# The two plain MLP steps as one block of four row tiles, lower k tiles first, and the rounded copies of the second norm on ScalarE

### Which function is being tuned?

```
x   = x + g1[:, None] * mix
h2  = rms_norm(x, norm2_g[layer]) * (1 + sc2[:, None]) + sh2[:, None]
ff  = (jax.nn.silu(h2 @ w_gate[layer]) * (h2 @ w_up[layer])) @ w_down[layer]
x   = x + g2[:, None] * ff
return rms_norm(x, final_g)
```

### What was edited?

The two plain steps become one block of four output tiles: gate 0, up 0, gate 1, up 1. Their lower rows are loaded first (`LOW_ROWS`) and all four are multiplied in half width, for token half 0 and then 1, into the banks P0, P1, T0 and S0. The upper rows (`HIGH_ROWS`) come next: tiles 0 and 1 in turns by `PAIR2`, then tile 2, then tile 3, all in full width. Upper rows go into weight slots 0, 1, 5 and 1 (`LATE_GU_SLOT`). On ScalarE and VectorE the splits of the first two upper rows move ahead of part 8 of h2; the third follows part 11 (on VectorE it follows `make_t(0)`), the fourth comes after `make_t(1)`, the first product and one `t_low`. The two Silus and products read P0 and P1, then T0 and S0; product sets wait for them one by one. T1's part 0 is rounded later, since slot 5 lies in T1. `BY_COPY` shrinks to part 0: of the other eleven parts ScalarE writes both the rounded and the unrounded value.

```diff
...
-        BY_COPY = (0, 2, 3, 5, 6, 11)
+        BY_COPY = (0,)
...
         T_DONE = 8
-        T_PARTS = ((0, 3), (0, 2), (0, 1), (0, 0), (1, 3), (1, 2), (1, 1), (1, 0))
+        T_PARTS = ((0, 3), (0, 2), (0, 1), (1, 3), (1, 2), (1, 1), (0, 0), (1, 0))
         DONE = KT - 2
...
         PAIR_SRC = (0, 2, 1, 3)
+        LOW_ROWS, HIGH_ROWS = (0, 2, 4, 6), (1, 3, 5, 7)
+        LATE_GU_SLOT = (0, 1, 5, 1)
         PAIR_MIX = [(0, 0), (0, 1), (1, 0), (1, 1)] + PAIR1[4:]
...
                 sp.wait_ge(lo_done, MLP0 + (-3, -2, -1, 2)[j])
-                load(j, w_gu[PAIR_SRC[j]], PW)
-
-            with sp.Fori(1, NPL) as f:
-                for j in range(4):
-                    sp.wait_ge(lo_done, 4 * f + (MLP0 + j - 3))
-                    load(j, w_gu[bass.ds(4 * f + j, 1)].rearrange("a p n -> (a p) n"), PW)
+                load(j, w_gu[LOW_ROWS[j]], PW)
+
+            for j in range(4):
+                sp.wait_ge(lo_done, MLP0 + j + 1)
+                load(j, w_gu[HIGH_ROWS[j]], PW)
...
+            four = (Pb[0], Pb[1], Tb[0], Sb[0])
             for th in range(2):
                 for k in range(HALF):
-                    if (th, k) == (0, 2):
+                    if (th, k) == (0, 1):
                         sum_half(1)
...
                         pe.wait_ge(mlp_ready, th * HALF // 2 + k // 2 + 1)
-                    for b, what in enumerate(("first", "second")):
+                    for b, what in enumerate(("first", "second", "third", "fourth")):
                         if (th, k) == (0, 0):
-                            pe.wait_ge(lo_done, MLP0 + b)
-                        mm = half_tile(Pb[b], ENTRY[what][0], k, th, th == 0 and k == 0, False)
+                            pe.wait_ge(lo_done, MLP0 + (0, 1, 3, 4)[b])
+                            if b == 2:
+                                pe.wait_ge(x_new, KT - 1)
+                        mm = half_tile(four[b], ENTRY[what][0], k, th, th == 0 and k == 0, False)
                         if (th, k) == (1, HALF - 1):
...
             seen = set()
-            for b, k in PAIR2:
+            for b, k in PAIR2 + [(b, k) for b in (2, 3) for k in range(HALF, KT)]:
                 if b not in seen:
-                    pe.wait_ge(lo_done, MLP0 + b + 3)
+                    pe.wait_ge(lo_done, MLP0 + 5 + b)
                     seen.add(b)
...
                     pe.wait_ge(mlp_ready, HALF + (k - HALF) // 2 + 1)
-                mm = whole_tile(Pb[b], ENTRY[("third", "fourth")[b]][0], k, k == KT - 1)
+                mm = whole_tile(four[b], LATE_GU_SLOT[b], k, k == KT - 1)
                 if k == KT - 1:
                     mm.then_inc(used, 1)
-            with pe.Fori(1, NPL) as f:
-                for g in range(2):
-                    pe.wait_ge(f_made if g else gated, f)
-                    for h in range(2):
-                        piece(4 * f + (MLP0 + 2 * g + h), h, Pb[g], H_hi, H_lo, half_kts(h), KT - 1)
...
             def product_set(f, first=False):
-                pe.wait_ge(gated, NPL) if first else pe.wait_ge(c11_made, nth(f) - 1)
+                pe.wait_ge(gated, 1) if first else pe.wait_ge(c11_made, nth(f) - 1)
                 form(f, "A11", Pb[0], B11, reopen=True)
                 if first:
-                    pe.wait_ge(f_made, NPL)
+                    pe.wait_ge(f_made, 1)
                     pe.wait_ge(t_lo, 2)
...
                 else:
+                    pe.wait_ge(gated, 2)
                     pe.wait_ge(t_lo, 4)
...
                 else:
+                    pe.wait_ge(f_made, 2)
                     pe.wait_ge(t_lo, 8)
...
             half_root(1)
-            for j in range(3, 12):
+            for j in range(3, HALF):
                 h2_parts(j)
-            def split_gu(f, j, slot_free=2):
-                split(MLP0 + 4 * f + j, j % 2, j, landings(j, f + GRP0), slot_free=slot_free)
+            def split_gu(j, free):
+                split(MLP0 + 4 + j, LATE_GU_SLOT[j], j, landings(j, 1 + GRP0), slot_free=MLP0 + 5 + j - free)
+
+            split_gu(0, MLP0 - 1)
+            split_gu(1, MLP0)
+            for j in range(HALF, 12):
+                h2_parts(j)
...
-            split_gu(1, 0, 4)
-            act.wait_ge(used, MLP0 + 3)
-            act.activation(gate, Pb[0][:, :], ACT.Silu).then_inc(gated, 1)
-            split_gu(1, 1)
+            split_gu(2, MLP0 + 4)
             for v, i in T_PARTS[0:3]:
                 t_high_part(v, i)
-            split_gu(1, 2)
+            act.wait_ge(used, MLP0 + 5)
+            act.activation(gate, Pb[0][:, :], ACT.Silu).then_inc(gated, 1)
+            split_gu(3, MLP0 + 6)
             for v, i in T_PARTS[3:6]:
                 t_high_part(v, i)
-            split_gu(1, 3)
+            act.wait_ge(used, MLP0 + 7)
+            act.wait_ge(f_made, 1)
+            act.activation(gate, Tb[0][:, :], ACT.Silu).then_inc(gated, 1)
             for v, i in T_PARTS[6:8]:
                 t_high_part(v, i)
-            act.wait_ge(used, MLP0 + 4 + 2)
-            act.wait_ge(f_made, 1)
-            act.activation(gate, Pb[0][:, :], ACT.Silu).then_inc(gated, 1)
             split_loaded(NPL, "A11", STR0 - 1)
...
-            def split_gu(f, j):
-                split(MLP0 + 4 * f + j, j % 2, j)
+            def split_gu(j):
+                split(MLP0 + 4 + j, LATE_GU_SLOT[j], j)
...
             scaled(6)
+            h2_low(4)
             scaled(7)
-            h2_low(4)
+            h2_low(5)
             scaled(8)
-            h2_low(5)
             h2_low(6)
...
             h2_low(7)
+            split_gu(0)
+            split_gu(1)
+            scaled(10)
             h2_low(8)
-            scaled(10)
-            h2_low(9)
             scaled(11)
-            h2_low(10)
-            h2_low(11)
+            for j in range(9, 12):
+                h2_low(j)
...
-            split_gu(1, 0)
             make_t(0)
+            split_gu(2)
+            make_t(1)
             dve.wait_ge(gated, 1)
-            dve.wait_ge(used, MLP0 + 4)
+            dve.wait_ge(used, MLP0 + 6)
             dve.tensor_tensor(ftile, gate, Pb[1][:, :], ALU.mult).then_inc(f_made, 1)
-            split_gu(1, 1)
-            make_t(1)
-            split_gu(1, 2)
-            t_low(3, 0, 1)
-            t_low(2, 0)
-            split_gu(1, 3)
-            t_low(2, 1)
+            t_low(3, 0)
+            split_gu(3)
+            t_low(3, 1)
+            t_low(2, 0, 1)
             t_low(1, 0, 1)
...
             dve.wait_ge(f_stored, 16)
-            dve.tensor_tensor(ftile, gate, Pb[1][:, :], ALU.mult).then_inc(f_made, 1)
+            dve.tensor_tensor(ftile, gate, Sb[0][:, :], ALU.mult).then_inc(f_made, 1)
...
```

### What did one profiled run look like?

The page is one execution under the profiler, slowest core; times in us unless marked ns, Lnnn a source line. Parts: engine busy times, 40 slices in busy tenths (PEclk is TensorE's granted clock), DMA queues, the critical chain, the costliest instruction groups (busy, mean ns, idle before and its releaser), DMA issues. The chain is left out here.

```text
span 2168.6 us, 33345 instructions
## 1 busy us (share of the span) xinstructions
PE 2151.2 (99%) x11210; PEld 1829.8 (84%) x11210; DVE 1735.9 (80%) x2437; ACT 919.3 (42%) x1285; POOL 204.3 (9%) x282
## 2 busy tenths in 40 slices
PE   9999999999999999999999999999999999999998
PEld 7888888877777888888888888888888888888887
DVE  7897776788877888989888988889888755999424
ACT  4434333455563227444444444444444433434222
POOL 6012222100020000000000000000000100000222
PEclk9999999999999999999999999999999999999999
DMA  9995666544427962333333333333333653434333
GB/s 346 356 370 155 210 222 218 180 169 171 146 98 289 370 221 77 120 118 130 121 116 121 121 130 114 120 117 128 121 116 120 247 160 118 136 106 163 113 98 112
DMA packets 140367, 361.23 MB, mean 167 GB/s; under 512 B 22076, under 2 KB 54988, under 8 KB 139800
## 3 DMA queue, kind: packets, MB, share of 16 engines
q1 hardware_dynamic: 129072, 321.70, 43.3%
q0 software_dynamic: 10224, 38.61, 5.0%
q10 hardware_dynamic: 1016, 0.22, 0.1%
HBM read 340.76 MB, written 19.71 MB: 166 GB/s over the span
## 5 line engine op out<-in xcount | busy, mean ns | idle before, releaser
L1986 DVE TENSOR_TENSOR W_lo<-raw,W_hi 128x1024 fp32r<-128x1024 f32 (+1 forms) x178 | 210.6, 1184 | 171.1 <-ACT W_hi L1386 169.1
L1386 ACT ACTIVATE W_hi<-raw 128x1024 fp32r<-128x1024 f32 (+1 forms) x178 | 181.8, 1022 | 364.3 <-PE T L864 97.0
L1769 ACT ACTIVATE W_hi<-raw 128x1024 fp32r<-128x1024 f32 x199 | 210.2, 1059 | 182.9 <-PE P L1230 92.2
L2572 DVE TENSOR_TENSOR W_lo<-raw,W_hi 128x1024 fp32r<-128x1024 f32 x199 | 243.1, 1222 | 54.3 <-ACT W_hi L1769 49.5
L2575 DVE TENSOR_TENSOR raw<-raw 128x1024 f32<-128x1024 f32 x200 | 243.5, 1219 | 0.1
L1769 ACT ACTIVATE H<-raw 128x1024 fp32r<-128x1024 f32 x151 | 159.7, 1058 | 170.7 <-PE PS L1230 74.7
L1230 PE MATMUL P<-H,W_hi 128*128 128x512 f32 x792 | 198.4, 392 | 0.3 <-DVE X L2811 0.3
L2572 DVE TENSOR_TENSOR H<-raw,H 128x1024 fp32r<-128x1024 f32 x151 | 183.8, 1218 | 0.0
L1230 PEld LDWEIGHTS P<-H,W_hi 128*128 128x128 f32 x792 | 142.6, 189 | 26.1 <-issue 0.5
L862 PE MATMUL PS<-H,W_hi 128*128 128x512 f32 x384 | 154.9, 403 | 0.1
L864 PE MATMUL PS<-H,W_lo 128*128 128x512 f32 x384 | 150.0, 391 | 0.0
(11 more groups left out here) (496 smaller groups left out, 4559.0 us busy)
## 6 DMA issues: line engine op xcount, KB each, us to landing
raw<-in_w_gu SPq DMA_DIRECT2D x176, 512.0 KB, 3.3
adar<-in_w_ada SPq DMA_DIRECT2D x78, 512.0 KB, 4.3
raw<-in_w_in SPq DMA_DIRECT2D x72, 512.0 KB, 4.3
att<-in_w_ada SPq DMA_DIRECT2D x31, 1024.0 KB, 10.7
att<-in_w_ada SPq DMA_DIRECT2D x52, 512.0 KB, 6.7
raw<-in_w_out SPq DMA_DIRECT2D x32, 512.0 KB, 5.5
raw<-in_w_down SPq DMA_DIRECT2D x32, 512.0 KB, 3.5
raw<-in_w_down SPq DMA_DIRECT2D x32, 448.0 KB, 3.3
```

What stands on the lines that cost most here:

```text
L1386: act.activation(w_parts(slot)[0][:, 0:cols], raw[:, raw_slot * PW:raw_slot * PW + cols], ACT.Copy).then_inc(hi_done, 1)
L1769: act.activation(form_parts(slots[a])[0], raw_form(FORM_RAW[a]), ACT.Copy).then_inc(hi_done, 1)
L1986: dve.tensor_tensor(lo[:, 0:cols], raw[:, raw_slot * PW:raw_slot * PW + cols], hi[:, 0:cols].bitcast(F32), ALU.subtract).then_inc(lo_done, 1)
L2572: dve.tensor_tensor(lo, raw_form(FORM_RAW[a]), hi.bitcast(F32), ALU.subtract).then_inc(lo_done, 1)
```

### How fast was the old version?

| | us |
|---|---|
| median of three runs | 2170.85 (2170.0 to 2171.9) |
| the profiled execution | 2170.49 |
| its span | 2168.6 |
| TensorE busy | 2151.2 (99%) |
| VectorE busy | 1735.9 (80%) |
| ScalarE busy | 919.3 (42%) |

### What was predicted before the run?

TensorE, busy 99%, was taken as the bound. Matmuls and old waits -3.2 us, tile 3 +2.2, first set +1.8 and +1.1, latencies and restarts some 0.4: taken as +2.4, median 2173.2, range 2169.5 to 2175.6.

### Faster or slower?

About level: a run takes 0.15% more time than it did.

The changed kernel takes 2174.05 us in the median of 21 runs (2172.23 to 2175.97), the kernel before 2170.85 in 21 (2169.8 to 2171.9). The ratio is 1.0015, 95% interval 1.0008 to 1.0021: slower by 3.2 us, or 1.7 to 4.6, which is 0.15% in the median. The forecast was 2173.2 with a range of 2169.5 to 2175.6. The profiled execution took 2173.77, its span 2171.7.

The account below looks back on a forecast made before the run.

Parts of the forecast that it names:

- TensorE's own work: Plain steps: 96 half matmuls for 48 whole cost +0.6 us; waits inside the norm go; 45.2 us to A11.
- The gain that was on offer: First set's A11 at 871.2 instead of 874.37 if TensorE alone set the pace: -3.1 us.
- ScalarE in the norm: Five more parts of h2 written twice add 5.4 us on ScalarE; last part at 852.7, 6.7 us later.
- VectorE behind the norm: VectorE's in-order chain after part 11 runs late: fourth row at 867.8, TensorE waits 2.1 us at tile 3.
- From S2 to the second set: From S2's start to the next set's A11: 13.94 us as in the earlier trace, no later wait found.
- Nothing gives it back: Behind the first set to the end: TensorE is the bound, so the +2.4 us delay stays.
- The sum +2.4: Total at S2's start: 882.2 to 882.3 instead of 879.93, kept as +2.4 us for the whole kernel.
- (a): Rival: TensorE is the bound and VectorE's backlog shorter than added up; -3.1 us, 2167.8; chance 0.08.
- (b): Rival: only tile 3's wait shows, the first set catches up; -1.0 us, 2169.8; chance 0.14, including up to +1.2.
- (c): Rival: in the norm ScalarE and VectorE take turns, delaying the whole chain; +4.9 us, 2175.8; chance 0.16.
- (d): Rival: TensorE's waits for h2 in the norm don't go; nearly excluded, no chance number given.

Follow-up runs that it names:

- e1: Changed kernel with the old copy list, VectorE again copying parts 0, 2, 3, 5, 6 and 11 of h2: median 2168.69 us, ratio 0.9991.
- e2: Kernel before with only the new copy list, ScalarE writing both values of parts 1 to 11: median 2175.18 us, ratio 1.0019.
- e7: Changed kernel with VectorE copying parts 0, 2 and 3 instead of only part 0: median 2171.67 us, ratio 1.0005.
- e3: Changed kernel plus small extra TensorE matmuls, 10 before the wait for A22's low half and 6 before S2's high half: median 2173.07 us, ratio 1.0009.
- e6: Changed kernel plus small extra TensorE matmuls ahead of three waits, 14 at the fourth tile, 14 in A22, 9 before S2: median 2172.87 us, ratio 1.0009.
- e10: Same kernel as e4 (kernel before with A22's split made late), timed again: median 2175.42 us, ratio 1.0021.
- e11: Changed kernel unaltered, run again: median 2173.61 us, ratio 1.0011.
- e4: Kernel before plus three extra dependent VectorE additions of 1024 columns ahead of A22's split in the first product set: median 2176.20 us, ratio 1.0022.
- e8: Same kernel as e4 (kernel before with A22's split made late), profiled again: 2173.51 us in one run.

### Why was the prediction right, and where it was off?

**TensorE's own work.** Right. The lower half runs from 825.92 to 849.48, 23.56 us for 192 half matmuls and the sum, forecast 23.4. The gain that was on offer is nearly all there in e1: 871.41 - 826.07 = 45.34 to A11 against 45.2 forecast. The widths kept to the rates of the earlier trace rows. The 109 and 216 ns that the Trainium skill's formula for the isolated gap gives (TensorE: Matmul & The Clock Gate, Back-to-back issue gap) aren't met in this trace either: 48 half matmuls start within 837.48 - 831.72 = 5.76 us, 120 ns each, and 48 whole ones within 860.39 - 849.48 = 10.91, 227 ns each.

**ScalarE in the norm.** Right to 0.3 us: the last part ends at 852.4, forecast 852.7. TensorE does not wait for h2 once in the block. That the copies are the cause was argued ahead and is shown by e1, e2 and e7.

**VectorE behind the norm.** Right. Forecast 867.8 for the fourth row, the tile starts at 867.63; forecast 873.4 for A11, measured 873.20; A22 and S2 wait 1.61 and 1.10 (forecast 1.8 and 1.1); S2 starts at 881.90, forecast 882.2.

**From S2 to the second set.** The term that was mis-sized. I took 13.94 us from the earlier trace rows and wrote that I found no later wait. There is none, but the stretch took 897.45 - 881.90 = 15.55: the matmuls behind the two waits ran at a lower granted clock, for which the forecast had no term. The chain itself gives 71.53 - 1.6 - 67.87 = +2.1 (e3 and e6 have 2.06 and 2.09) instead of +2.4, and the clock adds nothing to 2.7 on top, by execution (nothing by the mean clocks of 0.999, 1.6 and 2.7 in the two profiles). The range does not owe its success to the clock: fed, the changed kernel has medians of 2173.07 and 2172.87 (e3, e6), as near to the forecast of 2173.2.

**Nothing gives it back.** Not contradicted. The path is +3.66 and the profiled time +3.28; the block starts 0.08 us earlier, and what lies behind the path takes 2173.77 - 897.45 = 1276.32 us, 0.30 less than the 1276.62 before. The kernel before waits there once for x, at the head of a set of the down projection; the changed kernel does not. But that is no return of the delay: e3 arrives there 2.5 us later than the kernel before and waits, while e1 arrives 1.8 us earlier and does not.

```profile
1885.04 2.11 PE L1230 MATMUL P<-H,W_hi 128*128 128x512 f32 x8 [0.32 <-DVE X L2811]
...
1887.54 2.09 PE L1232 MATMUL P<-H,W_hi 128*128 128x512 f32 x8 [0.34 <-DVE X L2817]
```

(The first row is of the kernel before, the second of e3.) Over the thirteen profiles this rest lies between 1276.2 and 1277.0, and at 1277.7 in e10, so 0.3 us is within its spread. The sum +2.4 thus stood for +2.1 of waits and matmuls, +1.6 of clock and -0.4 from outside the path, +3.3 in the profiled execution (2173.77 - 2170.49). The median says +3.2.

**Rivals.** (a), TensorE as the bound, needs the chain 5 us shorter. With the old copies (e1) A11 does come 3.0 us earlier, but a wait before S2 halves the gain. (b) fell: the first set doesn't catch up. (c) fell as a mechanism: ScalarE had no gap between its parts, since VectorE stayed ahead with the scaled tiles; slower than +2.4 it became all the same, by the clock. (d) fell, as the waits for h2 are gone.

### What carries over to other kernels?

Work moved off a busy engine onto an idle one can lengthen the path: ask which of the two is late at that place, not which is busier in the mean. ScalarE was busy 43% of the time, yet in the norm it worked for nearly 30 us without a gap while VectorE waited for it again and again, and each of the five copies moved to it cost TensorE some 0.7 us (3.6 us in all, without the clock's part). A block that removes one engine's short waits only moves the need for data nearer to the next chain, so follow that chain in its queue's order until it meets the consumer again; and try the parts of a combined change one by one, here the one was worth -1.5 us and the other +3.2 or more.

### What did the runs show of the hardware?

The granted clock of TensorE fell from full (2.4 GHz) to the lower level (1.2) in the middle of a kernel that is 99% busy. In the three profiles with an unfed wait of 1.61 and one of 1.10 us close together (changed, e7, e11) it fell during the second wait, 0.1, 0.3 and 1.0 us before S2 began, stayed low for 3.4, 3.4 and 6.8 us, and cost 1.6, 1.5 and 2.7 us. In the two where the same waits were filled with small matmuls (e3, e6) it stayed full, and so it did behind the single wait of 1.64 us at the fourth tile. It also stayed full in the three profiles with waits of 1.35 and 1.10 us (e4, e8, e10); but mean clocks of 0.997 in five of 23 executions of that kernel, and in none of 87 of the kernel before beside these runs say that it very probably falls there too in some executions; no profile caught it. That feeding a wait prevents the fall is what the five profiles of the new block agree on, and the counts above bear it out: 12 of 22 fed executions at 0.999 against 4 of 32 unfed ones. In the times it is worth about 0.8 us in the mean (the 32 executions of the changed kernel against the 22 fed ones, not all on the same chip), less than the 1.6 of one fall, as it must be where not every execution has one. What decides whether a given execution falls stays open.

The start of one and the same stretch differs by up to 2 us between profiles of kernels that are identical up to there. Differences of 1 or 2 us are better read as a distance between two instructions around the edit than from whole times.
